# A two-layer decoder trunk on eight cores: the adaLN projection's tiles reordered, rotary angles and LayerNorm moved to VectorE, layer 1's tables loaded in layer 0

## What was changed

- The dots are placed anew: in layer 0 2, 3, 3, 3 in ZV, one in each U and Q, three in each GA and GB, 3, 2, 3, 2 in PA, 1, 2, 1, 2 in PB, one in each O, one in every second UP (five), and 2, 1, 1 in the three blocks of D0, D1 and D2. By the planner's rule, 15 tiles are now loaded ahead of block 11 (Q2) where 24 were, 63 ahead of block 35 where 72 were, and 12 from block 58 to block 67 where 8 were. The ring of tiles has six places.
- SyncE issues COND, four of the first tiles, X, the other twelve and then block 0. POS, CST's first part and COL are issued by ScalarE.
- VectorE computes the angles ahead of its first dots, eight instructions on 324 columns; the cosine comes from the sine of half the angle, squared, on ScalarE, ahead of the squares. ScalarE writes H ahead of HF, and U0 waits for a semaphore of HF's own.
- VectorE does all of the LayerNorm's affine in U1 to U3, two instructions for each tile of 1024 columns (`layer_norm`); ScalarE's pass and GpSimd's `affine` are gone.
- Layer 0's MIXB and MIXW are loaded before Q0. Layer 1's three tables are loaded before D's first block of layer 0, at places of their own (`LN1` at the end of the mixers' memory).
- The ring of tiles, once all dots are done, gives three more slots for blocks from block 70 on: most of layer 1 then runs with b - 15 for b - 12. SyncE waits for dot 80 there.

```diff
@@ -94,14 +94,16 @@
-RING, SPLIT, ADA_RING = 5, 4, 7
+RING, SPLIT, ADA_RING = 5, 4, 6
 HI_AHEAD, LO_AHEAD = 3, 2
 UNITS = [DT * len(q) for q in Q_ROWS]
 HALVED = (("KV", "ZV", "G", "UP", "D"), ("KV", "ZV"))
-ADA_DOTS = {"ZV": 3, "U": 3, "Q": 2, "GA": 2, "GB": 2, "PA": 2, "PB": 2, "O": 2, "D": 1}
+ADA_DOTS = {"ZV": (2, 3, 3, 3), "U": (1,) * 4, "Q": (1,) * 4, "GA": (3,) * 4, "GB": (3,) * 4, "PA": (3, 2, 3, 2),
+            "PB": (1, 2, 1, 2), "O": (1,) * 4, "UP": (0, 1) * 5 + (0,)}
+ADA_DOTS_DOWN = (2, 1, 1)
 class User:
@@ -298,27 +304,37 @@
...
-    CV = place("CV", [P, 2, 2, NO[0]], F32, o[0])
+    ln_at = (mixers_end - 4 * 2 * SGU) // 32 * 32
+    assert ln_at >= mixers + 4 * FT * 2 * NO[0]
+    LN.append(place("LN1", [P, 2, SGU], F32, ln_at))
+    MIXB.append(at("MIXB1", [P, GROUPS, NM[1]], F32))
...
+    assert len(tiles) == ADA_TILES
+    ada_at = o[0]
+    ADA = at("ADA", [P, ADA_RING, D], F32)
...
     last_down = first_b[(1, "KV", 0)] - 1
     for offset, end, after in ((h_at + 4 * DT * 2 * NI[1], h_at + 4 * DT * 2 * NI[0], first_b[(0, "UP", FT // 2 - 1)]),
-                               (mixers_free, mixers_end, last_down),
-                               (wh_at, wh_at + SPLIT * block_bytes, pieces[-1])):
+                               (mixers_free, ln_at, last_down),
+                               (wh_at, wh_at + SPLIT * block_bytes, pieces[-1]),
+                               (ada_at, ada_at + 4 * ADA_RING * D, tiles[-1] - LO_AHEAD)):
         offset = -(-offset // 32) * 32
         while offset + block_bytes <= end:
+            if offset >= ada_at and offset < ada_at + 4 * ADA_RING * D:
+                ada_slots.append(len(w_at))
...
@@ -494,29 +508,25 @@
...
-            sp.dma_start(COL[:], cols).then_inc(cols_in, 16)
             sp.dma_start(COND[:], cond.to_broadcast([P, D])).then_inc(cond_in, 16)
-            sp.dma_start(POS[:], positions.to_broadcast([P, COLS_X])).then_inc(pos_in, 16)
-            sp.dma_start(CST[:, 0:C_MASK], consts[:, 0:C_MASK]).then_inc(const_in, 16)
-            sp.dma_start(X[:], x).then_inc(x_in, 16)
-            first = [j for g in groups[:ADA_FIRST] for j in range(DT * g, DT * (g + 1))]
-            for j in first[:-2]:
+            for n, j in enumerate(first_dots):
+                if n == DT // 2:
+                    sp.dma_start(X[:], x).then_inc(x_in, 16)
                 sp.dma_start(ADA0[:, j, :], ada0[j]).then_inc(ada0_in[j], 16)
             for b, (l, kind, i, kt) in enumerate(blocks):
-                if b == 1:
-                    for j in first[-2:]:
-                        sp.dma_start(ADA0[:, j, :], ada0[j]).then_inc(ada0_in[j], 16)
-                if kind == "U" and i == 0:
-                    if l == 0:
-                        sp.wait_ge(mod_ready, ADA_FIRST)
-                    else:
-                        sp.wait_ge(w_done, last_down + 1)
-                        sp.wait_ge(mw_ready, 4 * l)
-                    sp.dma_start(LN[l][:], ln[l:l + 1].to_broadcast([P, 2, SGU])).then_inc(mix_in, 16)
-                    sp.dma_start(MIXB[l][:], mixb[l:l + 1, :, 0:NM[l]].to_broadcast([P, GROUPS, NM[l]])).then_inc(mix_in, 16)
-                    sp.dma_start(MIXW[:], mixw[l]).then_inc(mix_in, 16)
+                if (l, kind, i) == (0, "U", 0):
+                    sp.wait_ge(mod_ready, ADA_FIRST)
+                    sp.dma_start(LN[0][:], ln[0:1].to_broadcast([P, 2, SGU])).then_inc(ln_in, 16)
+                if (l, kind, i) == (0, "Q", 0):
+                    sp.dma_start(MIXB[0][:], mixb[0:1, :, 0:NM[0]].to_broadcast([P, GROUPS, NM[0]])).then_inc(mix_in, 16)
+                    sp.dma_start(MIXW[:], mixw[0]).then_inc(mix_in, 16)
+                if (l, kind, i, b) == (0, "D", 0, first_b[0, "D", 0]):
+                    sp.wait_ge(w_done, first_b[0, "O", 3] + 1)
+                    sp.wait_ge(mw_ready, 4)
+                    sp.dma_start(LN[1][:], ln[1:2].to_broadcast([P, 2, SGU])).then_inc(ln_in, 16)
+                    sp.dma_start(MIXB[1][:], mixb[1:2, :, 0:NM[1]].to_broadcast([P, GROUPS, NM[1]])).then_inc(mix_in, 16)
+                    sp.dma_start(MIXW[:], mixw[1]).then_inc(mix_in, 16)
...
@@ -525,9 +535,11 @@
                         sp.dma_start(ADA[:, t % ADA_RING], ada[t]).then_inc(ada_loaded[t % ADA_RING], 16)
                 if w_after[b] is not None:
                     sp.wait_ge(w_done, w_after[b] + 1)
+                if w_slot[b] in ada_slots and w_count[b] == 1:
+                    sp.wait_ge(ada_sum, ADA_TILES)
                 sp.dma_start(WS[w_slot[b]][:, 0:kt], weights[offsets[b]:offsets[b + 1]]
                              .rearrange("(p k n) -> p k n", p=P, k=kt)).then_inc(w_loaded[w_slot[b]], 16)
-                if b == RING - 1:
+                if b == first_b[0, "ZV", 3]:
                     sp.dma_start(CST[:, C_MASK:], consts[:, C_MASK:]).then_inc(masks_in, 16)
                     sp.dma_start(SINK[:].rearrange("p l t h -> p (l t h)"), sinks.to_broadcast([P, DEPTH * HEADS])).then_inc(sinks_in, 16)
             sp.wait_ge(fin_ready, DT)
@@ -905,17 +912,25 @@
...
+            act.dma_start(POS[:], positions.to_broadcast([P, COLS_X])).then_inc(pos_in, 16)
+            act.dma_start(CST[:, 0:C_MASK], consts[:, 0:C_MASK]).then_inc(const_in, 16)
+            act.dma_start(COL[:], cols).then_inc(cols_in, 16)
             act.wait_ge(cond_in, 16)
             A(COND[:], COND[:], ACT.Silu).then_inc(cond_ready, 1)
+            act.wait_ge(angle_ready, 1)
+            A(COS[:], SIN[:], ACT.Sin, scale=0.5)
...
+            A(COS[:], COS[:], ACT.Identity, scale=CST[:, C_ROT:C_ROT + 1], bias=1.0).then_inc(tables_ready, 1)
             act.wait_ge(x_in, 16)
...
             hi(0)
-            act.wait_ge(angle_ready, 1)
-            A(SIN[:], SIN[:], ACT.Sin)
-            A(COS[:], COS[:], ACT.Sin).then_inc(sine_ready, 1)
...
@@ -829,8 +841,8 @@
                         act.wait_ge(h_pre, DT * i + k + 1)
                         if i % 2 == 0:
                             shift = mod_cols(l, SH1)[:, k:k + 1]
-                            A(HF[l][:, k], NT[:, k % 4, MAIN0[l] - c0:m], ACT.Identity, bias=shift)
                             A(H[l][:, k, 0, c0 - IN0[l]:], NT[:, k % 4, 0:m], ACT.Identity, bias=shift).then_inc(h_hi, 1)
+                            A(HF[l][:, k], NT[:, k % 4, MAIN0[l] - c0:m], ACT.Identity, bias=shift).then_inc(h_plain, 1)
                         else:
                             A(H[l][:, k, 0, c0 - IN0[l]:], NT[:, k % 4, 0:m], ACT.Copy).then_inc(h_hi, 1)
                 elif u.kind == "ZV":
@@ -1115,11 +1132,13 @@
                         for kb, rows in enumerate(KEY_ROWS[l]):
                             ins = v.bn_aggr(MV[0:rows, kb, :], BN[0:rows, kb, :])
                         ins.then_inc(ln_var, 1)
-                elif u.kind == "U" and i == 1:
-                    dve.wait_ge(ln_root, l + 1)
-                    link(v.reciprocal(RSV[:], SD[:]))
-                    v.scalar_tensor_tensor(NMU[:], MV[:, :, 0], -1.0, RSV[:], ALU.mult, ALU.mult).then_inc(ln_scale, 1)
+                elif u.kind == "U":
+                    if i == 1:
+                        dve.wait_ge(ln_root, l + 1)
+                        link(v.reciprocal(RSV[:], SD[:]))
+                        dve.wait_ge(ln_in, 16 * (l + 1))
+                    if 0 < i <= len(KEY_ROWS[l]):
+                        layer_norm(l, i - 1)
                 elif u.kind == "Q":
                     wait_result(dve, u)
                     rot = TMP[:, :, 0:n]
@@ -1194,6 +1214,13 @@
                     else:
                         v.tensor_tensor(FF[l][:, two], c, result(u)[:, :, 0:NO[l]], ALU.mult).then_inc(free(u), 1)
+            def layer_norm(l, kb):
+                r = KEY_ROWS[l][kb]
+                vt = VT[l][0:r, kb, :]
+                link(v.scalar_tensor_tensor(vt, vt, MV[0:r, kb, 0:1], LN[l][0:r, 0, :], ALU.subtract, ALU.mult))
+                v.scalar_tensor_tensor(vt, vt, RSV[0:r, kb:kb + 1], LN[l][0:r, 1, :], ALU.mult, ALU.add).then_inc(vn_ready, 1)
             def late(u):
                 if u is None:
                     return
@@ -1241,18 +1268,28 @@
...
+            dve.wait_ge(pos_in, 16)
...
+            for part, acc in ((TP1, a1), (TP2, SIN[:]), (TP3, SIN[:])):
+                link(v.scalar_tensor_tensor(SIN[:], a2, -part, acc, ALU.mult, ALU.add))
+            v.tensor_scalar(SIN[:], SIN[:], PI_IN, -PI_IN, ALU.min, ALU.max).then_inc(angle_ready, 1)
...
+            for n, j in enumerate(first_dots):
+                if n == ADA_FIRST * DT - 4:
                     consume(users[0])
...
+                if n == ADA_FIRST * DT - 2:
+                    dve.wait_ge(cols_in, 16)
+                    consume(ada_users[SC1])
+                    norm_ahead(users[3])
+                dve.wait_ge(ada0_in[j], 16)
+                v.tensor_tensor_reduce(ADA0[:, j, :], ADA0[:, j, :], COND[:], 1.0, 0.0, ALU.mult, ALU.add,
+                                       accum_out=ADA_SUM[:, j:j + 1]).then_inc(ada0_sum, 1)
```

(9 more changed lines are left out.)

88 lines of the change are left out of this document (33 added, 55 removed).

## What the kernel has to compute

```python
mod = (c_act @ ada_w[l] + ada_b[l])[:, None, :]            # c_act = silu(c), six vectors of 1024
sh1, sc1, g1, sh2, sc2, g2 = jnp.split(mod, 6, axis=-1)
h = rms_norm(x, norm1_w[l]) * (1 + sc1) + sh1
q, k, v, z, gates = jnp.split(h @ w_in[l], [Q_END, K_END, V_END, Z_END], axis=-1)
q, k = rope(q), rope(k)                                    # 16 of 64 channels rotate
y_attn = sliding_window_attention(q, k, v, attn_sinks[l])  # window 128, 16 heads, 2 kv heads
y_sgu = spatial_gating(gelu(z), ...)                       # LayerNorm of v, causal mix in chunks of 128, u * f
merged = gate_a * (y_sgu @ proj_a[l]) + gate_b * (y_attn @ proj_b[l])
x = x + g1 * (merged @ w_out[l])
h2 = rms_norm(x, norm2_w[l]) * (1 + sc2) + sh2
x = x + g2 * conv_ffn(h2, ...)                             # silu(conv3(h2 @ gate)) * (h2 @ up) @ down, width 2816
```

## Where the time went without the edit

| | us |
|---|---|
| three timed runs | 722.83, 717.66, 702.41 |
| their median | 717.66 |
| the profiled execution, whole | 695.92 |
| its span, slowest core (3) | 694.1 |
| spans of the eight cores | 689.0 to 694.1 |
| busy PE, PEld, DVE, ACT, POOL | 578.7, 548.0, 416.7, 235.9, 77.0 |
| DMA | 197.39 MB, mean 284 GB/s |

### Profiler output for the unedited kernel

How to read it: one execution, slowest core, us unless ns; L and a number is a source line. 1 busy time by engine, 2 the same in 40 slices (tenths; PEclk the granted TensorE clock), 3 DMA queues, 4 the chain that set the end, 5 groups by cost and what they waited for, 6 DMA issues and landing times.

```text
span 694.1 us, 14617 instructions; the slowest of 8 cores (689.0 to 694.1 us)
## 1 busy us (share of the span) xinstructions
PE 578.7 (83%) x6220; PEld 548.0 (79%) x6220; DVE 416.7 (60%) x891; ACT 235.9 (34%) x484; POOL 77.0 (11%) x65
## 2 busy tenths in 40 slices
PE   0229999289999999939999999987979777598796
PEld 0129999278889999939999999987977667588695
DVE  0998766978665646587888888877235401232112
ACT  1256123023332200237666764366142310122211
POOL 3940305502100000000000000001051000000000
PEclk9759999689999999969999999998999989889999
DMA  7998999997468999944666679999699999979991
GB/s 242 318 338 298 339 319 340 334 327 257 178 245 284 313 311 342 342 164 169 213 227 242 221 225 302 339 329 277 233 287 328 340 360 322 339 247 326 341 342 72
DMA packets 36097, 197.39 MB, mean 284 GB/s; under 512 B 5056, under 2 KB 5440, under 8 KB 19520
## 3 DMA queue, kind: packets, MB, share of 16 engines
q1 hardware_dynamic: 36032, 196.45, 84.2%
HBM read 196.18 MB, written 0.26 MB: 283 GB/s over the span
## 4 chain that ended last, share of the span: by engine, by line
PE 68%; DMA 16%; issue 6%; DVE 5%; SPq 4%; ACT 1%; ACTq 0%; DVEq 0%
PE PS L648 28%; PE PS L628 15%; DMA ADA<-ada 14%; PE PS L629 7%; PE PS L666 6%; PE PS L574 3%; SPq L504 2%; DMA WS<-weights 2%; DVE ADA L971 2%; PE PS L601 1%; PE PS L745 1%; PE PS L585 1%; PE PS L732 1%; PE PS L734 1%; PE PS L733 1%
## 5 line engine op out<-in xcount | busy, mean ns | idle before, releaser
L648 PE MATMUL PS<-HF,WS 128*64 128x66 f32 (+1 forms) x2240 | 155.5, 257 | 18.4 <-issue 14.8
L648 PEld LDWEIGHTS PS<-HF,WS 128*64 128x64 f32 (+1 forms) x2240 | 146.6, 158 | 30.2 <-issue 28.3
L971 DVE CUSTOM_DVE_ANT_0 ADA<-ADA,COND 128x1024 f32<-128x1024 f32 x80 | 107.0, 1363 | 25.8 <-DMA ADA<-ada 25.6
L790 ACT ACTIVATE WH<-WS 128x2048 fp32r<-128x2048 f32 (+1 forms) x44 | 82.2, 1873 | 87.4 <-DMA WS<-weights 86.7
L628 PE MATMUL PS<-H,WH 128*128 128x392 f32 x352 | 105.1, 370 | 4.2 <-DVE H L1033 4.2
L961 DVE TENSOR_TENSOR WL<-WS,WH 128x2048 fp32r<-128x2048 f32 (+1 forms) x44 | 98.1, 2234 | 0.1
L629 PE MATMUL PS<-H,WL 128*128 128x196 f32 x352 | 90.1, 256 | 0.0
L628 PEld LDWEIGHTS PS<-H,WH 128*128 128x128 f32 x352 | 67.7, 192 | 4.6 <-issue 4.6
L629 PEld LDWEIGHTS PS<-H,WL 128*128 128x128 f32 x352 | 68.9, 196 | 0.0
L1301 POOL TENSOR_TENSOR MWM<-MIXW,CST 128x256 f32<-128x256 f32 (+4 forms) x24 | 17.7, 763 | 380.2 <-DMA MIXW<-mixw 319.4
L888 ACT ACTIVATE SM<-SM,NMX 128x257 f32<-128x257 f32 (+2 forms) x48 | 22.5, 469 | 109.4 <-DVE NMX L1226 109.4
(11 more groups left out here) (139 smaller groups left out, 890.3 us busy)
## 6 DMA issues: line engine op xcount, KB each, us to landing
WS<-weights SPq DMA_DIRECT2D x126, 1024.0 KB, 10.2
ADA<-ada SPq DMA_DIRECT2D x96, 512.0 KB, 13.9
WS<-weights SPq DMA_DIRECT2D x8, 768.0 KB, 14.8
LN<-ln SPq DMA_DIRECT2D x2, 1024.0 KB, 14.2
X<-x SPq DMA_DIRECT2D x1, 1296.0 KB, 12.4
MIXW<-mixw SPq DMA_DIRECT2D x2, 512.0 KB, 18.7
MIXB<-mixb SPq DMA_DIRECT2D x1, 784.0 KB, 23.1
CST<-consts SPq DMA_DIRECT2D x1, 768.0 KB, 24.6
```

The costliest lines, as they stand in the source:

```text
L648: ins = mm(PS[p0:p0 + width, 2 * u.slot + j, 0:n], WS[w_slot[b]][:, k, c:c + width], src[:, done + k, c0:c0 + n], start=done + k == 0, sto ...
L790: A(WH[:, piece(b), 0:kt], WS[w_slot[b]][:, 0:kt], ACT.Copy).then_inc(w_hi, 1)
L971: v.tensor_tensor_reduce(tile, tile, COND[:], 1.0, 0.0, ALU.mult, ALU.add, accum_out=ADA_SUM[:, n:n + 1]).then_inc(ada_sum, 1)
```

## A guess before measuring

TensorE is busy nearly throughout, so time is won where it stands still. -15.4 - 2.0 - 6.0 + 5.5 - 0.5 = -18.4 us takes 695.9 to 677.5; with 14 us for the runs' level, 692 us, range 671 to 707.

## Timing with the edit

Run time went down by 2.8%.

The changed kernel takes 681.86 us in the median of five runs, the kernel before 704.88 in its five. The ratio of the runs is **0.972, interval 0.9691 to 0.9749**: 2.8% faster, some 19.6 us. The profiled execution took 681.52 us (before 695.92), with a span of 679.7 on its slowest core, core 1. Two of the three times shown of the kernel before, 722.83 and 717.66, and one of 719.83 after, come from a slower state of the chip that the ratio leaves out; without them the kernel before takes 700.88 to 704.88 us.

A forecast was written before the change was run, and what follows sets the result against it.

The forecast's parts named there:

- The sum: All terms of the prediction added over the whole kernel: -18.4 us, from the profiled 695.9 to 677.5 us.
- The 14 us on top: Added to 677.5 us because timed runs stood above the profiled execution: middle between lowest and median of those shown, giving 692.
- First stop: TensorE's wait before layer 0's scores goes, scores at 125.4 us for 140.8: -15.4; full clock behind it: -2.0 us.
- the two reasons given for VectorE's lateness: Between 92 and 141 us: waits of 11.8 us for tiles, and dots of up to 3.35 us during GpSimd's affine.
- Opening: Start of the kernel up to KV: same bytes before block 0, H at 46.0 us for 45.95: 0, ends -1.5 and +2.5.
- The third dot: In GA and GB, one more dot, +1.15 us on VectorE within 1.9 us of room: 0, ends 0 and +4.
- O to G: Layer 0: nine tiles fewer ahead of block 35, G follows O3's end by 7.3 us, not 13.4: -6.0, ends -6.5 and -3.
- D of layer 0: Four tiles more load in a full DMA stage, VectorE stops at late tiles: +5.5 us, ends 0 and +9.
- they fit: Layer 1's tables (1.8 MB, 6 us) and one tile, moved ahead of D's blocks, fit in DMA time free in G and UP.
- Layer 1: Three more slots and earlier tables do nothing; GpSimd's affine leaves Q's way: -0.5 us, ends -2 and 0.
- B: Rival: layer 1 from U on waits for weights, so more slots save 9.3 us: -27.7, about 682; chance 0.13.
- The prediction's distance: In layer 1, TensorE stops under "issue" about once every 160 matmuls, some 320 instructions, read as the fetch of its instructions.

The follow-up runs named there:

- e2_dots_old: The changed kernel with the old placement of the dots, all else new; 700.6 us, ratio 1.001 to the kernel before.
- f2_four_ga: The changed kernel with four dots in each GA (three before) and none in O; 685.6 us, ratio 0.9739 to the kernel before.
- e1_dots_only: The kernel before with only the new placement of the 80 dots; 679.9 us, ratio 0.9719 to the kernel before.
- e4_tables_late: The changed kernel with layer 1's three tables loaded ahead of U0 of layer 1 again; 681.3 us, ratio 0.9733 to the kernel before.
- f1_tables_g2: The changed kernel with layer 1's tables loaded ahead of G2's block (37); 679.2 us, ratio 0.9646 to the kernel before.
- e3_no_slots: The changed kernel without the three slots in the ring's memory, layer 1 with 12 slots; 682.6 us, ratio 0.9764 to the kernel before.

## Review

### Why the prediction was right, and where it was not

The time came out at 681.9 for 692, inside the range, and faster as forecast. The two parts of the number erred in opposite directions. The sum, -18.4, lies between the median of the cores (-16.6) and the runs (2.8% of some 700, -19.6); on the slowest cores of the two profiles it is -14.4, since the cores now lie further apart. The 14 us on top for the level of the runs should have been 5 to 9 before and none after, where the profiled execution and the median differ by 0.3 us. So the 10 us between 692 and 681.9 are 14 too many on top, less some 4 too many taken off.

*First stop, -15.4 and -2.0.* Right: -16.0, and -3.1 behind it for -2.0. The scores start at 123.7 us on core 1, for 125.4 predicted. Of the two reasons given for VectorE's lateness one did not bind: without the slow dots and with the old bytes (e2_dots_old) the scores come as long after KV as before. It did no harm, since the sum took both away. An affine instruction takes 1.28 us on VectorE; I had taken 1.22 from the dot, and 3.35 as the upper end.

*Opening, 0.* Inside its ends: -1.3. On core 1 the order is the one forecast: the `hi` of block 0 starts at 44.3, H at 46.1 and KV at 47.4 us, with 44.1 and 46.0 predicted for the first two. KV starts at 44.4 to 47.9 us over the eight cores, so the closeness of these figures is in part luck.

*The third dot, 0.* Right, and f2_four_ga shows that the room ended there.

*O to G, -6.0: the step that failed.* It is -2.9 in the median of the cores and -1.2 on the slowest, with -3 as the near end. "The weights are there before O3 ends" compared nine tiles, 14 us of DMA time, with the old clock time of O's end. But TensorE comes there 19.7 us earlier itself, so the DMA engines, busy for 0.93 of the mixers, are as late as before or nearly so. The right reckoning was bytes against the time that is left for them, not bytes alone. e1_dots_only bears this out: with the same tiles and O's end 3 us later, the step takes 8.4 us for 10.2. The 7.3 us behind X were right.

*D of layer 0, +5.5.* The total came out by luck (+1.8 + 1.7 + 2.3 = 5.8): two sizes were wrong and cancel. The four tiles, priced at 5.5, cost 2.6 in e1_dots_only, which has them and not the tables (no stop ahead of D, D +0.3, the step after it +2.3), and 2.0 in e4_tables_late; the tables, priced at nothing, make the other 3 to 4. The places were wrong too. I had it as VectorE waiting for tiles, and 5 us after D3; the `hi` of blocks 68 and 69 ahead of the squares, named in passing, is what came. VectorE waits for tiles 0.7 us in two pieces, less than the 5.5 in six before; the lateness fell on weights. And "they fit" was wrong for the tables: G and UP had the room by their average share, but by the time block 55 is queued, the engines have no slot to load into ahead, and the tables' 1.8 MB, some 5.5 us at 335 GB/s, come right where D's weights are due (the stop of 3.3 us). f1_tables_g2 shows the same bytes at no cost 100 us earlier.

*Layer 1, -0.5.* Right: -0.2 and -0.2. B is excluded by e3_no_slots. TensorE's stops there are the same as in the earlier trace rows; the chain of waits shows them at a fixed distance (core 1, start us, us, what):

```profile
563.75 3.96 PE PS L660 x127
567.71 3.48 issue
571.20 5.51 PE PS L660 x127
576.71 0.88 issue
577.59 3.96 PE PS L660 x127
581.54 2.99 issue
```

127 matmuls, each with its weight load, are 254 instructions; with the two of TensorE's sequencer that lie between, the trace has 256 from one of these stops to the next. The page of the profile lists, among its DMA queues, number, MB and share:

```profile
q8 instruction: 49, 0.80, 0.5%
```

That is 16 KB each. On core 1 one of these packets moves in each of the 13 stops of over 0.8 us, or starts up to 1.4 us ahead of it, and TensorE goes on 1.1 to 1.6 us after the packet's end: the stops are the fetch of its instructions. The prediction's distance, one stop for 160 matmuls, was too long because it was an average, and some of these points pass with hardly a stop. The Trainium skill (Runtime: NRT & Kernel Launch, Instruction fetch mechanics) has the sequencer fetch its instructions by DMA in blocks of 256: by that rule the trace agrees in the distance. The page also has the cost mostly hidden; here it is not: with the DMA engines at a share of 0.96 the stops are up to 3.5 us, and the view of waits of layer 1 from U on gives, in total, number and longest:

```profile
PE PS L660 <- issue: 23.8, 13, 3.5
```
